# The last 64 of 256 tokens take their experts by gathered rows on VectorE, the other 192 stay dense

## The chip, the core and the metric

One core of a Trainium2 chip runs the whole program. The metric is the device time of one execution in microseconds (us), the median of three runs. Engines are named as in the profile: PE is TensorE's matmul side, PEld its weight loads, DVE is VectorE, ACT is ScalarE, POOL is GpSimd, SP is SyncE, which issues most of the DMAs.

## What is computed

Two model blocks run one after the other on 256 tokens of 2048 channels, in float32. The change touches the mixture of experts of the second block (`peer`), cut here to what matters:

```python
q = (xn @ w_pq).reshape(B, S, 8, 2, 128)
s1 = einsum('bshd,hnd->bshn', q[..., 0, :], sub_k1)   # 8 heads, 128 keys each
s2 = einsum('bshd,hnd->bshn', q[..., 1, :], sub_k2)
v1, i1 = top_k(s1, 16); v2, i2 = top_k(s2, 16)
vs, ci = top_k(v1[..., :, None] + v2[..., None, :], 16)      # 16 of 256 pairs
eidx = e1 * 128 + e2                                   # 16384 experts
gates = softmax(vs)
# per token: 8 heads x 16 experts = 128 (expert, gate) pairs
act = gelu(einsum('tkd,td->tk', expert_u[eidx], xn))
out = einsum('tk,tkd->td', act * gates, expert_v[eidx])
```

`expert_u` and `expert_v` are tables of 16384 rows of 2048 numbers, 128 MB each. The output of this stage is added to the residual, and a gated projection (`pg`) follows.

## The kernel before

The weights come as a stream of panels of 128 x 2048 numbers (1 MB), through a ring of two slots (`ring`), each panel as four quarters of 256 KB that SP issues (`refill`, L601). PE has the matmuls of nearly all stages in an order written out by hand, one block of code for each engine; the engines meet by semaphores.

Most panels go through a split into a high and a low part. ACT writes `whi` from the ring (`high_quarter`, L475, the activation of L484), DVE and POOL write `wlo`, the rest (`rests`, L491, the subtraction of L497: POOL the quarters 0 and 2, DVE 1 and 3; `rests_all`, L499, the same with all four on one engine, L505). `whi` and `wlo` have one buffer each, so quarter g of the next panel can be written once PE has used quarter g of this one (`quarter_used`). PE multiplies high by high, high by low and low by high, each in one pass of the float32r type.

The stage of the experts treats all 16384 experts as dense. Its parts in order of time:

- `pq` (16 panels): the queries. Then one panel `subk` gives the scores `s12`, which ACT copies from PSUM.
- `eu` (128 panels): `expert_u` times the tokens, by the split. The first 36 panels (`NARROW`) run as three matmuls of 256 columns per block of 128 channels (`project_split`, L676); the other 92 as one of 512 columns, with high and low tokens side by side, and one of 256 (`project_wide`, L705). ACT applies GELU. The result stays on chip as `A`, 128 tiles of 128 experts x 256 tokens.
- Beside the first panels of `eu`, DVE does the routing: `top16` (L2065) over the scores, the sums of pairs, `top16` again, then 48 `digit_part` steps (L2103), woven in with the rests of 12 panels (`DIGITS`), that look up the two key numbers of each pair. It ends with `place` and `weight` (`pk_et`, L2130). Until then POOL makes the rests of 20 panels (`OWN`).
- POOL then adds each gate to its place in a dense table of gates in DRAM (`gates`, zeroed long before), by indirect DMAs of 128 single numbers each: 8 heads x 2 halves of the tokens x 16 pairs (L2937 to L2945). After the last has landed it loads the table back, four tiles at a time (`gate_load`, L2949).
- `ev` (128 panels): `expert_v`. DVE multiplies a tile of `A` by its gates (`gate`, L2150), ACT copies it to a high tile, DVE subtracts for the low tile (`tile_rest`, L1810), PE adds 24 matmuls of 128 x 512 per panel into all eight PSUM banks (`accumulate_all`, L782: two blocks of tokens, three products, four quarters), and ACT, DVE and POOL split the panel as above. Tiles are made ready ahead of PE, in two buffers.
- Then the sums are turned back to channels (`turn_sums`, L812), added to the residual, and `pp` and `pg` end the program.

Of the kernel before, what the change touches and what calls it, by code (L numbers as in the profile page):

```python
# [60 lines left out]
OWN = 20  # L61
# [3 lines left out]
DIGITS = 12  # L65
NARROW = OWN + DIGITS + 4

# [14 lines left out]
def _runs():  # L82

    names, runs = list(PANELS) + [None], []
    for a, b in zip(names, names[1:]):
        first, end, split = PANELS[a], NPANELS if b is None else PANELS[b], a in SPLIT
# [17 lines left out]
SPLIT = ("cx", "cx2", "v", "v2", "o", "if", "ga", "gb1", "ga2", "gb0", "gb", "gc1", "merge", "wout", "up", "down", "in2", "wout2", "pq", "eu", "ev", "pg")  # L104
# [3 lines left out]
def split_index(n):  # L108

    return sum(min(n, end) - first for first, end, split in RUNS if split and first < n)  # L110


def is_split(n):
    return any(split and first <= n < end for first, end, split in RUNS)
# [13 lines left out]
XQ = {name: 4 * k for k, name in enumerate(("hn", "merged", "y", "eu"))}  # L128
# [110 lines left out]
def two_blocks_kernel(nc, xT, stream, params, consts, mixc, pT, pos, outT):  # L239
    ctx = ExitStack()  # L240
    with ctx:
# [16 lines left out]
        with nc.sbuf_tensor("parked", [P, 8192], F32) as parked:  # L258
            res2 = parked[:, KD * T:2 * KD * T]
        xhl = sb("xhl", [P, 2, KD * T], F32R)  # L260
# [15 lines left out]
        with nc.sbuf_tensor("mhl", [P, 2 * KD * T], F32R) as mhl:  # L276
# [3 lines left out]
        first_down, first_ev = ([first[:, k * T:(k + 1) * T] for k in range(2)]  # L280
                                for first in (within("first_down", 12288, 2 * T, F32R), within("first_ev", NK * T, 2 * T, F32R)))
# [6 lines left out]
        gates = nc.dram_tensor("gates", (NK * P * T, 1), F32, kind="Internal").ap()  # L288
        gate_rows = gates.rearrange("(p n) o -> p (n o)", p=P)
        gate_tiles = gates.rearrange("(e p t) o -> p e (t o)", p=P, t=T)  # L290
# [111 lines left out]
        A = area3(0, NK * T)  # L402
        q2 = area3(0, 16 * T)
        SCR = NK // 2 * T
# [12 lines left out]
        TAIL = NK * T  # L417
        pTs = area3(22 * T, 2 * T)
        place = area3(TAIL, T).bitcast(U32)
        weight = area3(TAIL + T, T)  # L420
        gate_ring = [area3(TAIL + (2 + 4 * k) * T, 4 * T) for k in range(2)]
        zeros = area2(29312, 2048)
# [6 lines left out]
        par_in, con_in, mix_in, pos_p_in, out_st = (sem(s) for s in ("par_in", "con_in", "mix_in", "pos_p_in", "out_st"))  # L429
# [7 lines left out]
        y_hi, y_lo, x_back = sem("y_hi"), sem("y_lo"), sem("x_back")  # L437
# [3 lines left out]
        res_parked, res_back = sem("res_parked"), sem("res_back")  # L441
        zeroed = sem("zeroed")
# [196 lines left out]
        def _(pe):  # L639
# [65 lines left out]
            def project_wide(n, p, i=None, tiles=None, middle=None):  # L705
# [3 lines left out]
                for g in range(4):  # L709
# [11 lines left out]
                    if middle and g == 1:  # L721
                        middle()
# [2436 lines left out]
```

## Time and profile before

| | us |
|---|---|
| median of three runs | 3596.76 (3595.84 to 3599.39) |
| the profiled execution, its span from the first to the last instruction | 3593.7 |
| its own time beside the span | no separate figure; the median of the runs is 3.1 above the span |
| PE busy | 3541.8 (99%) |
| DVE, ACT, POOL busy | 2191.9 (61%), 1785.1 (50%), 1885.4 (52%) |
| PE in `eu`, first to first matmul of `ev` | 2052.52 to 2776.65 |
| PE in `ev`, to the turning of the sums | 2776.65 to 3473.00 |

How to read it: the times within the span are microseconds from its start. A row of the timeline is a run of like instructions: start, length, engine, line, operation, written and read tile, count, and in brackets the idle time before it with what ended it. A row of a table by stretch gives for each engine the busy time and the number of instructions, then the clock that TensorE was granted (1.00 is 2.4 GHz, 0.50 is 1.2 GHz), the busy share of the 16 DMA engines, and GB/s. A busy PE is not a PE at its peak.

### The profile page before, as it was taken

Reading aid. Unit: us, or ns where it says so; the run is one execution under the profiler, and the core shown is the slowest. Engines: PE = TensorE matmul, PEld = TensorE weight load, DVE = VectorE, ACT = ScalarE, POOL = GpSimd, SP = SyncE. Lnnn points to the kernel's source line nnn. Section 1 sums busy time; section 2 is a strip of 40 time slices with the busy share of each in tenths; the row PEclk is TensorE's granted clock in tenths of the full one; section 3 lists DMA queues with packets and bytes.
Section 4 is the critical chain, followed back from the end, with each engine's and each line's share of the span. In section 5 each row is a group of like instructions: output and inputs, shape, how many; then the busy total and the mean of one; then the engine's idle time right before and its main releaser. Section 6 shows DMA issues by size and latency. Waiting matters only on the chain.

```text
span 3593.7 us, 71500 instructions
## 1 busy us (share of the span) xinstructions
PE 3541.8 (99%) x21668; PEld 3167.0 (88%) x21668; DVE 2191.9 (61%) x3512; ACT 1785.1 (50%) x3065; POOL 1885.4 (52%) x1357
## 2 busy tenths in 40 slices
PE   8999999999999999999999999999999999999999
PEld 6889998999888888888879999888888888888889
DVE  6779765656888885336646597555556433333355
ACT  1154464645444444556445556455555555555554
POOL 0037675555444444444145491888885555555534
PEclk9999999999999999999999999999999999999999
DMA  5454554665677755664435555888787776777755
GB/s 177 141 164 147 159 162 134 183 202 181 221 234 234 234 193 186 192 193 145 139 116 191 164 186 180 190 188 188 187 187 210 229 216 216 216 216 216 221 180 167
DMA packets 388760, 672.45 MB, mean 187 GB/s; under 512 B 75968, under 2 KB 76096, under 8 KB 386080
## 3 DMA queue, kind: packets, MB, share of 16 engines
q1 hardware_dynamic: 344304, 630.46, 56.2%
q0 software_dynamic: 44336, 40.39, 5.7%
q8 instruction: 75, 1.23, 0.1%
q14 instruction: 45, 0.37, 0.0%
HBM read 649.58 MB, written 21.10 MB: 187 GB/s over the span
## 4 chain that ended last, share of the span: by engine, by line
PE 80%; DVE 10%; issue 5%; DVEq 1%; ACT 1%; POOL 1%; DMA 0%; SPq 0%; ACTq 0%; POOLq 0%
PE ps L714 10%; PE ps L798 9%; PE ps L799 9%; PE ps L802 9%; PE ps L700 8%; PE ps L693 8%; PE ps L697 8%; PE ps L718 5%; PE ps L660 4%; DVE arena L1377 3%; DVE wlo L497 2%; DVE ps L1795 2%; DVE arena L1374 1%; DVE ps L1371 1%; PE ps L1126 1%
## 5 line engine op out<-in xcount | busy, mean ns | idle before, releaser
L484 ACT ACTIVATE whi<-ring 128x512 fp32r<-128x512 f32 x2208 | 1371.0, 631 | 1279.0 <-PE ps L802 437.1
L497 POOL TENSOR_TENSOR wlo<-ring,whi 128x512 fp32r<-128x512 f32 x714 | 950.0, 1332 | 1035.8 <-ACT whi L484 1035.0
L497 DVE TENSOR_TENSOR wlo<-ring,whi 128x512 fp32r<-128x512 f32 x702 | 602.2, 869 | 776.8 <-ACT whi L484 752.3
L714 PE MATMUL ps<-xhl,whi 128*128 128x512 f32 x2880 | 786.3, 394 | 0.0
L714 PEld LDWEIGHTS ps<-xhl,whi 128*128 128x128 f32 x2880 | 492.2, 189 | 66.1
L798 PE MATMUL ps<-whi,xhl 128*128 128x512 f32 x1360 | 529.0, 389 | 0.0
L799 PE MATMUL ps<-whi,xhl 128*128 128x512 f32 x1360 | 529.0, 389 | 0.0
L2944 POOL DMA_INDIRECT gates<-arena x256 | 422.4, 1650 | 150.3 <-issue 78.3
L718 PEld LDWEIGHTS ps<-xhl,wlo 128*128 128x128 f32 x2880 | 441.8, 189 | 63.6 <-DVE wlo L497 2.5
L718 PE MATMUL ps<-xhl,wlo 128*128 128x256 f32 x2880 | 458.3, 281 | 1.6 <-DVE wlo L497 1.6
L802 PE MATMUL ps<-wlo,xhl 128*128 128x512 f32 x1360 | 418.6, 389 | 0.0
L693 PE MATMUL ps<-xhl,whi 128*128 128x256 f32 x2432 | 398.3, 286 | 2.2 <-ACT xhl L558 1.4
L700 PE MATMUL ps<-xhl,wlo 128*128 128x256 f32 x2432 | 392.6, 284 | 4.9 <-POOL wlo L505 2.4
L697 PE MATMUL ps<-xhl,whi 128*128 128x256 f32 x2432 | 393.6, 284 | 1.6 <-DVE xhl L564 1.4
L505 DVE TENSOR_TENSOR wlo<-ring,whi 128x512 fp32r<-128x512 f32 x384 | 257.7, 692 | 222.6 <-ACT whi L484 222.4
L505 POOL TENSOR_TENSOR wlo<-ring,whi 128x512 fp32r<-128x512 f32 x212 | 284.4, 1368 | 151.5 <-ACT whi L484 148.5
L693 PEld LDWEIGHTS ps<-xhl,whi 128*128 128x128 f32 x2432 | 337.4, 192 | 5.4 <-ACT xhl L558 2.0
L700 PEld LDWEIGHTS ps<-xhl,wlo 128*128 128x128 f32 x2432 | 336.2, 192 | 6.6 <-POOL wlo L505 3.2
L697 PEld LDWEIGHTS ps<-xhl,whi 128*128 128x128 f32 x2432 | 336.9, 192 | 3.0 <-DVE xhl L564 2.9
L798 PEld LDWEIGHTS ps<-whi,xhl 128*128 128x128 f32 x1360 | 255.3, 188 | 53.0
L799 PEld LDWEIGHTS ps<-whi,xhl 128*128 128x128 f32 x1360 | 255.3, 188 | 52.9
L802 PEld LDWEIGHTS ps<-wlo,xhl 128*128 128x128 f32 x1360 | 255.3, 188 | 52.9
(261 smaller groups left out, 3744.4 us busy)
## 6 DMA issues: line engine op xcount, KB each, us to landing
ring<-stream SPq DMA_DIRECT2D x2380, 256.0 KB, 3.6
gates<-arena POOLq DMA_DIRECT2D x16, 1024.0 KB, 5.2
arena<-gates POOLq DMA_DIRECT2D x32, 512.0 KB, 6.2
gates<-arena POOLq DMA_INDIRECT x256
res<-xT SPq DMA_DIRECT2D x4, 512.0 KB, 8.0
res<-xT POOLq DMA_DIRECT2D x1, 2048.0 KB, 11.1
outT<-res POOLq DMA_DIRECT2D x1, 2048.0 KB, 9.8
parked<-outT POOLq DMA_DIRECT2D x1, 2048.0 KB, 10.4
```

Source lines behind the costliest of these rows:

```text
L484: act.activation(quarters(whi, g), quarters(ring[:, n % SLOTS, :], g), ACT.Copy).then_inc(w_hi, 1)
L497: eng.tensor_tensor(quarters(wlo, g), quarters(ring[:, n % SLOTS, :], g), quarters(whi, g).bitcast(F32), ALU.subtract).then_inc(done, 1)
L505: eng.tensor_tensor(quarters(wlo, g), quarters(ring[:, n % SLOTS, :], g), quarters(whi, g).bitcast(F32), ALU.subtract).then_inc((w_lo_pool ...
L693: pe.matmul(out, block(whi, k), hi[k], start=(k == 0), stop=False)
L697: pe.matmul(out, block(whi, k), lo[k], start=False, stop=False)
L700: mm = pe.matmul(out, block(wlo, k), hi[k], start=False, stop=(k == KD - 1))
L714: pe.matmul(ps[:, p % 4, :], block(whi, k), xhl[:, :, k * T:(k + 1) * T], start=(k == 0), stop=False, skip_group_check=True)
L718: mm = pe.matmul(ps[:, p % 4, 0:T], block(wlo, k), xhi[:, k * T:(k + 1) * T], start=False, stop=(k == KD - 1), skip_group_check=True)
L798: pe.matmul(ps[:, 4 * b + g, :], block(hi, b), whi[:, w], start=first, stop=False)
L799: pe.matmul(ps[:, 4 * b + g, :], block(lo, b), whi[:, w], start=False, stop=False)
L802: mm = pe.matmul(ps[:, 4 * b + g, :], block(hi, b), wlo[:, w], start=False, stop=end)
L2944: pool.indirect_dma_start(gates, bass.IndirectOffsetOnAxis(ap=place[:, c:c + 1], axis=0), weight[:, c:c + 1], None, compute_op=ALU.add).th ...
```

## The change

The tokens are parted: the first 192 (`TD`) stay dense in `eu` and `ev`, the last 64 (`TG`) take rows of the two tables.

- `eu` is no longer split. PE multiplies the ring's float32 panel by 192 columns of `nxe` in plain float32 (`project_plain`), 16 matmuls per panel. ACT, DVE and POOL have no high or low parts there; ACT still applies GELU. SP refills a quarter when PE has used it.
- After two panels of `eu` PE turns the normalised channels of the last 64 tokens into rows, twice, one copy on each half of the partitions (32 matmuls); ACT copies them to `xtm`.
- The routing is the same, its 48 digit steps without rests between them; at its end come the row numbers `row_u`, `row_v` and `own_weight` for the 64 tokens, each gather having 2 x 64 rows: for every token the pairs k and k + 8.
- POOL makes no rests in `eu`. From `pk_et` it issues the gate writes of the 192 tokens (8 x (16 + 8) = 192 indirect DMAs instead of 256), then 64 (`STEPS`) gathers of 128 rows of 8 KB from `expert_u` (1 MB each, new input `expert_rows`), in four buffers; from the fifth on each waits until DVE is done with the gather four before it. Then come the loads of the gate table.
- DVE reduces each gather against `xtm` (one `tensor_tensor_reduce` over 2048 columns, 64 in all) before it makes the first gated tiles for `ev`.
- `ev` runs 20 matmuls of 128 x 512 per panel instead of 24 (192 tokens in high and low fit three blocks of columns). ACT and POOL split its panels as before. DVE multiplies by gates and subtracts on 192 tokens, and after its first rest of every panel adds half a gathered `expert_v` row times its activation to the sums (`own_value_half`, 1024 columns, 128 in all). POOL issues a gather of `expert_v` rows after every second panel's rests, 64 in all.
- `turn_sums` turns the dense rows of 192 tokens and, by matmuls with `halves`, adds and turns the two halves of the 64.

The core of the diff, cut:

```diff
+TD = 192
+TG = T - TD
+HALF_K = TOPK // 2
+STEPS = PH * HALF_K
-OWN = 20
-DIGITS = 12
-NARROW = OWN + DIGITS + 4
 # SP
+                if split == 2:
+                    for q in range(4):
+                        if q < 3:
+                            sp.wait_ge(quarter_used, turn(i, 6, 3 * quarter_index(n - 2) + q + 1))
+                        else:
+                            sp.wait_ge(panel_done, turn(i, 2, n - 1))
+                        fill(n, q, i)
 # PE
+            def project_plain(j, i=None):
+                n, p = PANELS["eu"] + j, OUT["eu"] + j
+                pe.wait_ge(evac_done, turn(i, 4, p - 3))
+                for q in range(4):
+                    wait_landed(pe, n, q, i, 4)
+                    for k in range(4 * q, 4 * q + 4):
+                        mm = pe.matmul(ps[:, p % 4, 0:TD], slot(n, k), nxe[:, k * T:k * T + TD], start=(k == 0), stop=(k == KD - 1))
+                    mm.then_inc(quarter_used if q < 3 else panel_done, 1)
+            def accumulate_experts(n):
+                def one(k, i=None, first=False, end=False):
+                    pe.wait_ge(tile_lo, turn(i, 8, FT + 2 * k + 2))
+                    parts = first_ev if first else pair_tile[k % 2]
+                    hi, both, lo = parts[:, 0:P], parts[:, P:2 * P], parts[:, 2 * P:3 * P]
+                    for g in range(4):
+                        upper_ready(n + k, g, i, 4)
+                        pe.matmul(ps[:, g, :], hi, whi[:, w], start=first, stop=False)
+                        pe.matmul(ps[:, g, :], lo, whi[:, w], start=False, stop=False)
+                        pe.matmul(ps[:, 4 + g, :], both, whi[:, w], start=first, stop=False)
+                        quarter_ready(n + k, g, i, 4)
+                        pe.matmul(ps[:, g, :], hi, wlo[:, w], start=False, stop=end)
+                        mm = pe.matmul(ps[:, 4 + g, :], both, wlo[:, w], start=False, stop=end)
 # DVE
-            for j in range(DIGITS):
-                for g in range(4):
-                    rest_one(dve, PANELS["eu"] + OWN + 1 + j, g)
-                    digit_part(4 * j + g)
+            for k in range(48):
+                digit_part(k)
...
+            for k in range(STEPS):
+                rows = u_rows[k % 4]
+                dve.wait_ge(row_in[k % 4], row_before[k % 4] + 16 * (k // 4 + 1))
+                tell("own_step", dve.tensor_tensor_reduce(rows, rows, xtm, 1.0, 0.0, ALU.mult, ALU.add, own_act[:, k:k + 1]))
...
                 for k in range(1, 9):
                     gate(k + 1, i)
-                    tile_rest(k, A, FT, i, 8)
-                    rests(dve, PANELS["ev"] + k, i, 8)
+                    expert_tile(k, i)
+                    value_rest(k, 1, i)
+                    own_value_half(k - 1, i)
+                    value_rest(k, 3, i)
+            def own_value_half(t, i=None):
+                dve.wait_ge(row_in[t // 2 % 4], turn(i, 16, row_before[t // 2 % 4] + 16 * (t // 8 + STEPS // 4 + 1)))
+                dve.wait_ge(S["own_step"], turn(i, 8, STEPS + t + 1))
+                part = slice(t % 2 * 1024, (t % 2 + 1) * 1024)
+                N["own_step"].mark(stt(sums[t % 2], v_rows[t // 2 % 4][:, part], w, sums[t % 2], ALU.mult, ALU.add))
 # POOL
-            rests(pool, PANELS["eu"])
-            pool.wait_ge(w_lo_dve, 2 * split_index(PANELS["eu"] + 1))
-            rests_alone(PANELS["eu"] + 1, OWN)
+            def gather_u(k):
+                if k >= 4:
+                    pool.wait_ge(S["own_step"], k - 3)
+                pool.indirect_dma_start(u_rows[k % 4], None, expert_rows, bass.IndirectOffsetOnAxis(ap=row_u[:, k:k + 1], axis=0)) \
+                    .then_inc(row_in[k % 4], 16)
             pool.wait_ge(S["pk_et"], 1)
             for h in range(PH):
-                for b in range(2):
+                for b, count in enumerate((TOPK, HALF_K)):
                     if h:
-                        pool.wait_ge(scattered[b], 16 * TOPK * h)
+                        pool.wait_ge(scattered[b], 16 * count * h)
...
-            for b in range(2):
-                pool.wait_ge(scattered[b], 16 * TOPK * PH)
+            for k in range(STEPS):
+                gather_u(k)
+            for b, count in enumerate((TOPK, HALF_K)):
+                pool.wait_ge(scattered[b], 16 * count * PH)
             for q in range(2):
                 gate_load(q)
+            pool.wait_ge(S["own_step"], STEPS)
+            for k in range(2):
+                gather_v(k)
+            rests(pool, PANELS["ev"])
...
+            for j in range(1, NK):
                 rests(pool, PANELS["ev"] + j)
+                if j % 2 and 4 <= (j + 5) // 2 < STEPS:
+                    gather_v((j + 5) // 2)
+                if j % 4 == 0 and j // 4 + 1 < NK // 4:
+                    pool.wait_ge(S["gated"], j)
+                    gate_load(j // 4 + 1)
```

ACT's part: in `eu` it only applies GELU to each panel's 192 columns; near the end, after the panel third from last, it waits for the first gated tile, as before. It applies GELU to the 64 tokens' activations (`own_act`) after the last panel of `eu`.

## Rows read from the trace of the kernel before

**Rows 1.** Busy time by stretch, the stages pq, eu (three stretches), ev, end.

```profile
core 0: us, PE busy (x) PEld busy (x) DVE busy (x) ACT busy (x) POOL busy (x), PEclk, DMA share, GB/s
2052.00:2242.00 190.00, 189.99 (x1584) 189.79 (x1584) 164.20 (x468) 114.55 (x184) 104.19 (x80) 1.00 0.59 188
2242.00:2743.00 501.00, 501.00 (x2907) 440.11 (x2906) 291.99 (x445) 254.09 (x447) 422.35 (x256) 1.00 0.80 187
2776.00:3473.00 697.00, 697.00 (x3078) 577.33 (x3077) 278.90 (x513) 363.43 (x641) 356.94 (x286) 1.00 0.71 219
```

**Rows 2.** Timeline of PE: first matmuls of eu and of ev, turning of the sums.

```profile
2052.52 0.72 PE L693 MATMUL ps<-xhl,whi 128*128 128x256 f32 x4
...
2776.65 0.40 PE L798 MATMUL ps<-whi,first_ev 128*128 128x512 f32 x1
...
3473.00 3.66 PE L820 MATMUL ps<-con,arena 128*128 128x128 f32 x32
3476.49 0.81 PE L1343 MATMUL ps<-arena,ring 128*128 128x256 f32 x3
```

**Rows 3.** Timeline of PE: plain float32 matmuls of an early stage.

```profile
189.36 41.71 PE L660 MATMUL ps<-arena,ring 128*128 128x256 f32 x192
```

**Rows 4.** Timeline of DVE and POOL: the routing's end, the gate writes.

```profile
2158.39 1.41 DVE L2098 CAST arena<-arena 128x512 f32<-128x512 uint32 x1
2171.64 0.69 DVE L580 TENSOR_TENSOR wlo<-ring,whi 128x512 fp32r<-128x512 f32 x1 [11.85 <-ACT whi L484]
...
2242.33 1.97 POOL L2944 DMA_INDIRECT gates<-arena  x1 [72.07 <-DVE arena L1371]
...
2741.07 1.88 POOL L2944 DMA_INDIRECT gates<-arena  x1 [0.31 <-issue]
2746.98 1.63 POOL L2952 DMA_DIRECT2D arena<-gates  x2 [4.02 <-DMA gates<-arena]
```

**Rows 5.** What uses the gate table: durations ns min, median, max, first and last start.

```profile
L2944 POOL DMA_INDIRECT gates<-arena x256: 1542/1543/2073, 2242.3 to 2741.1; - x128
```

**Rows 6.** Busy time by stretch: full DMA queues, and PE after an idle spell.

```profile
8.00:18.00 10.00, 6.04 (x16) 4.53 (x16) 7.11 (x7) 5.10 (x7) 6.55 (x3) 0.91 1.05 406
2782.00:2790.00 8.00, 8.00 (x37) 6.64 (x36) 6.12 (x8) 4.41 (x8) 4.75 (x5) 1.00 0.99 389
...
16.00:18.00 2.00, 0.00 (x0) 0.00 (x0) 2.00 (x2) 1.10 (x3) 1.92 (x2) 0.54 1.07 437
...
20.00:22.00 2.00, 2.00 (x6) 1.60 (x5) 1.68 (x10) 0.00 (x0) 0.00 (x0) 0.50 0.18 73
```

**Rows 7.** DMA queues in 2782 to 2790: packets, MB, share of 16 engines; page, whole span.

```profile
q1 hardware_dynamic: 884, 1.62, 54.4%
q0 software_dynamic: 106, 1.47, 43.5%
...
q1 hardware_dynamic: 344304, 630.46, 56.2%
```

**Rows 8.** Timeline of POOL and DVE at the head of ev, where their operations overlap.

```profile
2780.99 2.99 POOL L497 TENSOR_TENSOR wlo<-ring,whi 128x512 fp32r<-128x512 f32 x2 [3.33 <-ACT whi L484]
2784.39 1.30 POOL L497 TENSOR_TENSOR wlo<-ring,whi 128x512 fp32r<-128x512 f32 x1 [0.41 <-ACT whi L484]
...
2781.45 1.37 DVE L497 TENSOR_TENSOR wlo<-ring,whi 128x512 fp32r<-128x512 f32 x1 [0.46 <-ACT whi L484]
2782.98 1.55 DVE L497 TENSOR_TENSOR wlo<-ring,whi 128x512 fp32r<-128x512 f32 x1 [0.15 <-ACT whi L484]
2784.46 1.51 DVE L1371 TENSOR_TENSOR arena<-arena 128x256 f32 x1
2786.09 0.42 DVE L1371 TENSOR_TENSOR xhl<-arena,xhl 128x256 fp32r<-128x256 f32 x1
```

**Rows 9.** Groups by line and shape, DVE and POOL: count, busy us, mean ns.

```profile
L1377 DVE SCALAR_TENSOR_TENSOR arena<-arena 128x1024 f32<-128x1024 f32 x16 | 19.6, 1225 | 14.9 <-ACT arena L2247 14.5
L497 POOL TENSOR_TENSOR wlo<-ring,whi 128x512 fp32r<-128x512 f32 x254 | 335.1, 1319 | 334.4 <-ACT whi L484 334.4
```

More of the change, by code:

```diff
@@ L2142, in _ @@
[L2142 to L2147 removed]
+            L(tt(turned.rearrange("p (h k) -> p h k", k=16), c3, gsum.unsqueeze(2).to_broadcast([P, 16, 16]), ALU.mult))
+            L(dve.tensor_copy(weight[:, 0:P], turned[:, 0:P]))
+            in_halves(own_weight, turned, high)
+            in_halves(weight[:, P:TD], turned, low)
@@ L2150, in gate @@
+            for h in range(2):
+                tell("own_step", dve.memset(sums[h], 0.0))
             def gate(k, i=None):
@@ new lines, in value_rest @@
+            def value_rest(k, g, i=None):
+                n = PANELS["ev"] + k
+                dve.wait_ge(w_hi, turn(i, 32, 4 * split_index(n) + g + 1))
+                dve.tensor_tensor(quarters(wlo, g), quarters(ring[:, n % SLOTS, :], g), quarters(whi, g).bitcast(F32),
+                                  ALU.subtract).then_inc(w_lo_dve, 1)
+            dve.wait_ge(evac_done, OUT["eu"] + 2)
+            for k in range(2):
+                gate(k)
+            expert_tile(0)
+            rests(dve, PANELS["ev"])
@@ L2787, in _, with expert @@
-            turns = (NK - NARROW) // 4 - 1
-            with act.Fori(0, turns) as i:
-                N["ex_act"].enter(i, 4)
-                for j in range(NARROW, NARROW + 4):
-                    expert(j, i)
-                N["ex_act"].leave(turns)
+                tell("route_copied", fn(s12[:, g * BANK:(g + 1) * BANK], ps[:, 4 + g % 4, :], ACT.Copy))
+            def expert(j, i=None):
+                act.wait_ge(panel_done, turn(i, 4, PANELS["eu"] + j + 1))
+                c = A[:, j * TD:(j + 1) * TD] if i is None else A[:, bass.ds(i * (4 * TD) + j * TD, TD)]
+                evac.link(fn(c, ps[:, j % 4, 0:TD], ACT.Gelu_apprx_tanh))
@@ new lines, in experts @@
+            def experts(e, end):
+                with act.Fori(0, (end - e) // 4) as i:
+                    evac.enter(i, 4)
+                    for j in range(e, e + 4):
+                        expert(j, i)
+                    evac.leave((end - e) // 4)
+            assert OUT["eu"] % 4 == 0
+            for j in range(2):
+                expert(j)
+            for c in range(4):
+                act.wait_ge(S["route_pe"], c + 8)
+                tell("route_copied", fn(xtm[:, c * BANK:(c + 1) * BANK], ps[:, 4 + c, :], ACT.Copy))
@@ L2793, in _ @@
+            for j in (2, 3):
+                expert(j)
+            experts(4, 24)
+            act.wait_ge(S["pk_g"], 1)
+            tell("route_act", fn(cval, cval, ACT.Exp))
+            experts(24, 52)
+            act.wait_ge(S["pk_et"], 1)
+            experts(52, NK - 4)
             for j in range(NK - 4, NK):
+                if j == NK - 1:
+                    high_parts(act, PANELS["ev"])
                 expert(j)
```

317 lines of the change are left out of this document (181 added, 136 removed).

## The prediction

> **What bounds the kernel now.** I read the stretches first, then PE's timeline, then the engines that the change loads. In the stages of the experts PE is busy without a gap: 190.0 of 190, 501.0 of 501 and 697.0 of 697 us [rows 1], while DVE and ACT are busy about half the time. The reader is to see there that PE sets the pace, and that the DMA engines are already at a share of 0.6 to 0.8. PE's timeline gives the lengths: `eu` 2052.5 to 2776.65, 724 us, and `ev` 2776.65 to 3473.0, 696 us or 5.44 a panel [rows 2]. POOL's writes of the gates fill 2242 to 2743 and are hidden under `eu`: 256 of them, 1.95 us from one to the next, and the last has landed 30 us before PE turns to `ev` [rows 2, 4].
>
> **The change, part by part.** The sum is made against the profiled span, 3593.7; the median of the runs stands 3.1 above it.
>
> PE in `eu`. 192 plain matmuls of 256 columns took 41.71 us, 0.217 each (the profile counts two instructions for one float32 matmul) [rows 3]; 32 instructions of 128 columns took 3.49, 0.109 [rows 2]. Half-way between, 192 columns cost 0.163. A panel has 16 x 2: 5.22 us, 128 of them 668. Turning the 64 tokens adds 64 instructions of 0.109, 7 us. Left to itself, PE would leave `eu` at 2052.5 + 675 = 2727.5, 49 earlier than now. The change hides much more under this stage than the old one did, so this end doesn't decide.
>
> When POOL can start. The routing's last cast ends at 2159.8, then DVE waits 11.85 us for ACT and weaves its 48 digit steps with rests [rows 4]. All of this waiting and weaving goes. Without its place behind the rests of the first panel the routing starts about 1 us earlier; 48 steps of 512 elements at 0.72 (0.69 and the gap to the next) make 34.6; about 25 small operations at the end cost 6 to 7. So `pk_et` comes at 2200 instead of 2242. The 192 writes take 192 x 1.85 (the median of 1.54 and the gap of 0.31) to 192 x 1.95: 354 to 375 [rows 4, 5]. With DVE idle meanwhile I take 365: they end at 2565.
>
> The gathers of `expert_u`. No row shows a gather of 8 KB rows, so their price is bounded by what the DMA engines carried with full queues. At 2565 PE has 162.5 / 5.22 = 31 panels to go; two of them lie in the ring, but two panels of `ev` will be fetched behind them. So 31 panels and 64 gathers, 95 x 1.049 = 99.6 MB, must come in before the last gather and the last panel both are there. Two stretches with full queues carried 406 and 389 GB/s, and the best 2 us carried 437 [rows 6]; from the share that the stream's small packets took over the whole span, 630.46 MB in 0.562 of 3593.7 us, the engines would be full at 312 [rows 7]. The second stretch is nearest, a POOL transfer of long rows beside the stream, where the two got 184 and 203 GB/s [rows 7]. I take 395: 252 us. The ends are 228 (437) and 319 (312). POOL's own issue (64 x 1.95 = 125 us) and DVE's 64 reductions (2.3 each by the step from 512 to 1024 columns, 147 us) [rows 4, 9] lie beside that. The last gather lands at 2565 + 252 = 2817, where PE alone would have been done at 2727: the stage that hid POOL's queue no longer does.
>
> To the first matmul of `ev`. POOL loads gates only behind its last gather, DVE makes the first gated tile only behind its last reduction. Chain: reduction 2.3, clearing the sums and gating 1.8, ACT's first tile and first quarter of `whi` about 1.5: 6 us. PE has been idle and comes back at half clock: after the idle spell that ends near 19, its granted clock was 0.50 until 22 [rows 6]; I count 3 us. So `ev` begins at 2826, 49 later than now.
>
> PE in `ev`. 20 matmuls for 24 make 4.53 us a panel where the trace has 5.44. But DVE and POOL are new on the path. When both work, each waits for the other: POOL's second subtraction ends at 2783.98 and DVE's, begun at 2782.98, ends 0.55 later; POOL's third ends at 2785.69, 1.16 after that, and DVE's of 256 elements 0.28 later, although 512 elements take 0.69 and 256 take 0.42 alone [rows 4, 8]. So they take turns, 1.16 for POOL's and about N / 0.96 GHz for DVE's. Per panel the turns sum up to: POOL 2 x 1.16; DVE 2 x 0.55, gating 0.22, low tiles 0.15 and 0.08, the own half 1.08 (1.225 alone [rows 9]): 4.95. That is already over PE's 4.53. DVE's queue is in order, so it also pays its starts: alone its six operations need 3.47, less some 0.28 where one starts under the end of another, 3.19; each POOL operation holds it up 1.08 to 1.10 (1.51 - 0.42 [rows 8]), 2.16. Sum 5.35 a panel, and I take that. Its ends are 4.95 and 6.07 (all alone durations in a row: 3.47 + 2 x 1.30). The transfers, 1.05 + 0.52 + 0.10 MB a panel, need 4.2 at 395 GB/s and 5.35 at 312: hidden below DVE. `ev` lasts 128 x 5.35 = 685, 11 less than now, though a sixth of PE's work is gone.
>
> The page "SBUF — State Buffer" of the Trainium skill (section "SBUF: two separate sides") says that DVE and GpSimd share one port pair, held for the full instruction, so that the loser blocks completely. Rows 8 agree on the blocking, but show less than the full duration held; by the page's wording the panel would cost the upper end, 6.07, and `ev` 777 us.
>
> Edges. POOL issues four gathers (4 x 1.95) and a reload of 2 MB among its rests for the first two panels, and PE waits for these: 6. At the end DVE adds the last half (1.2) before it copies the sums, and turning takes 80 instructions instead of 32: 5. Fewer zeroes to write, fewer rests before `eu`: under PE's work, nothing.
>
> Sum: + 49 + 6 - 11 + 5 = + 49. Span 3643, median 3646.
>
> **Rivals.**
> - *PE paces `ev`* (faster). If the pair of DVE and POOL packs better than their rows say, the panel falls to 4.53: 128 x 0.82 = 105 less, 3541. For it: today `ev` shows almost no waiting of PE with both at work. Against: the turns alone sum to 4.95. It decides from a panel of 4.97 us, below which the change as a whole gains. Chance 0.17.
> - *The DMA engines are full at 312* (slower): the gathers end 67 us later, 3713. For it the share of 0.71 at 219 GB/s [rows 1]; against it rows 6. Chance 0.14.
> - *Gathers are served first.* With 8 KB against 2 KB a turn the stream gets a fifth: the gathers end at 2777, but PE has fetched 16 panels by then and needs 15 x 5.22 after: it leaves `eu` at 2855, 3675. Against: 184 to 203 above [rows 7]. Chance 0.10.
> - *DVE and POOL add up in full*, 6.07 a panel, + 92: 3738. Against: rows 8. Chance 0.09.
>
> **How the numbers follow.** The forecast itself, gathers past the end of `eu` and `ev` paced by DVE's turns, gets 0.50: 3646, by itself 3600 to 3695. The predicted time is that of this case. The range reaches to 3560 and 3730: it leaves out most of the first rival and the last. A measurement of this kernel can tell about 0.2% (7 us) from no change. Faster: 0.17, and 0.03 for the forecast with panels near 4.95. Same: 0.06. Slower: the rest, 0.74.
>
> **What the profile would show.** Gate writes from 2200 at 1.85 to 1.95; gathers from about 2565; PE in 5.2 us panels of `eu` until then, slower after, and idle before the first `ev` matmul at about 2826; DMA near 395 GB/s in between. In `ev` PE waits in each panel, DVE busy or blocked nearly always, own halves of 1.2 to 2.4 us. I am wrong if the gathers are done while PE is still in `eu` (the DMA price), if `ev` panels are below 5.0 (the turns), or if gathers take POOL or DVE longer than their bytes.

## The result and the profile after

The changed kernel takes 3657.2 us (3655.67 to 3658.15, four runs), the kernel before 3596.94 on the same chip: a ratio of 1.0168 (95% interval 1.0154 to 1.0183), slower by 60.3 us. The forecast was 3646, slower by 49. The profiled execution has a span of 3655.9, 62.2 above that of before.

The page of the changed kernel, its 40 slices of 91 us (rows as on any page: tenths of busy time, then the DMA engines' share and GB/s):

```profile
PE 3415.1 (93%) x20692; PEld 3078.7 (84%) x20692; DVE 2373.0 (65%) x3386; ACT 1445.8 (40%) x2544; POOL 1835.6 (50%) x1341
...
PE   8999999999999999999999999999449888888899
...
DVE  6779756556888884346456790000771899999985
...
DMA  5455554665666756654346569999997999999965
GB/s 174 140 164 152 156 162 133 198 192 174 222 224 221 220 189 186 194 175 150 125 135 198 171 202 201 202 202 215 415 414 268 309 310 309 315 310 310 310 220 167
```

PE did 127 us less work (3541.8 before) and the kernel is longer all the same. Two places show where that went: the two slices in which PE has a 4 and the DMA engines carry 415 GB/s (the gathers of `expert_u`), and the row of 8s in `ev`, where DVE has the 9s instead.

The stretches that answer to [rows 1]: `eu` beside the gate writes, `eu` beside the gathers, `ev`.

```profile
core 0: us, PE busy (x) PEld busy (x) DVE busy (x) ACT busy (x) POOL busy (x), PEclk, DMA share, GB/s
2192.00:2547.00 355.00, 355.00 (x2187) 355.00 (x2186) 0.00 (x0) 30.22 (x74) 294.85 (x192) 1.00 0.91 202
2560.00:2740.00 180.00, 89.11 (x456) 72.53 (x456) 131.09 (x114) 4.63 (x14) 53.37 (x57) 1.00 1.02 415
2900.00:3500.00 600.00, 523.54 (x2238) 415.92 (x2239) 582.84 (x672) 309.92 (x557) 419.41 (x308) 1.00 0.91 312
```

The timeline of PE (it answers to [rows 2]): `eu` begins, the 64 tokens are turned (x64), PE starves one quarter of a panel at a time, the gathers are over, `ev` begins, the sums are turned.

```profile
2050.13 10.57 PE L761 MATMUL ps<-arena,ring 128*128 128x192 f32 x64
2060.62 3.71 PE L1408 MATMUL ps<-con,arena 128*64 128x128 f32 x64
...
2646.72 1.57 PE L761 MATMUL ps<-arena,ring 128*128 128x192 f32 x8 [1.60 <-DMA ring<-stream]
2649.89 1.57 PE L761 MATMUL ps<-arena,ring 128*128 128x192 f32 x8 [1.60 <-DMA ring<-stream]
...
2757.01 1.57 PE L761 MATMUL ps<-arena,ring 128*128 128x192 f32 x8 [1.05 <-DMA ring<-stream]
2759.32 78.27 PE L761 MATMUL ps<-arena,ring 128*128 128x192 f32 x480 [0.74 <-DMA ring<-stream]
2837.29 0.53 PE L867 MATMUL ps<-whi,first_ev 128*128 128x512 f32 x1
...
3532.07 0.29 PE L891 MATMUL ps<-con,arena 128*128 128x128 f32 x1
```

So `ev` begins 60.6 us later than before (2837.29 against 2776.65), lasts 694.8 instead of 696.4, and what follows takes 123.8 instead of 120.7. These three differences, + 60.6, - 1.6 and + 3.1, are the 62.2 of the spans.

What POOL issued, from the views of these lines (durations ns min, median, max, first and last start): the gate writes, the gathers of `expert_u`.

```profile
L3094 POOL DMA_INDIRECT gates<-arena x192: 1543/1545/1672, 2191.3 to 2546.8; - x192
...
L3076 POOL DMA_INDIRECT arena<-expert_rows,arena x32: 936/936/996, 2548.6 to 2740.2; - x32
L3076 POOL DMA_INDIRECT parked<-expert_rows,arena x32: 933/936/938, 2551.2 to 2746.6; - x32
```

From the fifth on, one gather follows another every 3.17 us. In that time the stream brings the quarter that PE then multiplies in 1.57 us, and PE waits 1.60 for the next. The share of each queue while this lasts (2600 to 2740: packets, MB, share of the engines; q0 carries POOL's transfers, q1 the stream):

```profile
q0 software_dynamic: 6368, 46.39, 80.3%
q1 hardware_dynamic: 6366, 11.59, 21.7%
```

The two queues have the same number of packets, to 2 in 6366. The gathers' packets are four times as long (8 KB against 2 KB, each queue with some short ones), so they get 331 GB/s and the stream 83. When the last gather has landed (2757), PE still has 15 panels to do and does them at its own pace, 78 us; the DMA engines carry 240 GB/s then. What PE lost is first of all the wait: 100.8 us of the whole execution for the stream at this line (from the page: busy us, mean ns, then the idle time before it).

```profile
L761 PE MATMUL ps<-arena,ring 128*128 128x192 f32 x4096 | 683.0, 328 | 100.8 <-DMA ring<-stream 100.8
```

Beside the wait, a quarter that begins after one takes 1.57 us instead of 1.30 (78.27 for 60 quarters): 64 of them, 17 us. Where PE never waits it needs 670 us for `eu` (2053.96 to 2723.91 in the run with spread gathers below); here it took 787, 117 more.

In `ev`, steady state, two panels of DVE's timeline and what POOL did beside it:

```profile
3065.66 2.32 DVE L1464 SCALAR_TENSOR_TENSOR parked<-arena,parked 128x1024 f32<-128x1024 f32 x1
3067.91 0.68 DVE L2271 TENSOR_TENSOR wlo<-ring,whi 128x512 fp32r<-128x512 f32 x1
3068.51 1.89 DVE L1458 TENSOR_TENSOR arena<-arena 128x192 f32 x1
...
3072.34 1.27 DVE L1464 SCALAR_TENSOR_TENSOR parked<-arena,parked 128x1024 f32<-128x1024 f32 x1
...
3074.14 0.34 DVE L1458 TENSOR_TENSOR arena<-arena 128x192 f32 x1
...
3065.60 1.30 POOL L517 TENSOR_TENSOR wlo<-ring,whi 128x512 fp32r<-128x512 f32 x1 [0.75 <-ACT whi L504]
3067.05 1.80 POOL L3083 DMA_INDIRECT arena<-stream,arena  x1
3068.87 2.66 POOL L517 TENSOR_TENSOR wlo<-ring,whi 128x512 fp32r<-128x512 f32 x2
```

The half row of 1024 columns takes 1.27 us alone and 2.32 when it starts beside POOL's subtraction: 1.05 more. The gating takes 0.34 alone and 1.89 at the other place, where it ends 0.20 after the first of POOL's two subtractions (3068.87 and half of 2.66): 1.55 more. The subtraction that DVE ran beside POOL's issue of a gather at 3067.05 kept its length, 0.68; whether the issue has a part in the hold-up of the gating, which begins before POOL's record of the subtraction, is not shown. DVE has hardly a gap (582.84 of 600 us busy), and two panels repeat every 10.76 us, 5.38 a panel. The waits of 2900 to 3500 agree:

```profile
ACT whi L504 <- PE ps L872: 263.3, 386, 2.0
...
PE ps L867 <- DVE pair_tiles L1458: 77.6, 56, 1.4
ACT whi L504 <- DMA ring<-stream: 25.8, 40, 1.3
```

PE waits for DVE's low tile; nobody waits long for the DMA engines, though their share is 0.91. Whether these are off the path all the same was one of the questions for the runs.

### The profile page after: what moved, and what is told of

Read it like the earlier page. It is cut to its first block, busy times and chain, and to the rows that moved or that the text cites. A ratio compares the mean times of both kernels' runs of the same rounds, so it can differ in the third digit from the quotient of the medians.

```text
span 3655.9 us, 67105 instructions
## 1 busy us (share of the span) xinstructions
PE 3415.1 (93%) x20692; PEld 3078.7 (84%) x20692; DVE 2373.0 (65%) x3386; ACT 1445.8 (40%) x2544; POOL 1835.6 (50%) x1341
## 3 DMA queue, kind: packets, MB, share of 16 engines
q0 software_dynamic: 51504, 166.19, 14.2%
## 4 chain that ended last, share of the span: by engine, by line
PE 58%; DVE 22%; issue 9%; DMA 6%; DVEq 2%; ACT 1%; POOL 1%; SPq 0%; ACTq 0%; POOLq 0%
PE ps L761 16%; PE ps L728 6%; PE ps L721 6%; PE ps L725 6%; DMA ring<-stream 6%; PE ps L688 4%; DVE arena L1458 4%; DVE wlo L2271 4%; DVE parked L1464 4%; DVE arena L1464 2%; PE ps L838 2%; PE ps L839 2%; PE ps L842 2%; DVE wlo L517 2%; DVE ps L1882 1%
## 5 line engine op out<-in xcount | busy, mean ns | idle before, releaser
L504 ACT ACTIVATE whi<-ring 128x512 fp32r<-128x512 f32 x1696 | 1059.1, 631 | 1085.9 <-PE ps L872 296.1
L761 PE MATMUL ps<-arena,ring 128*128 128x192 f32 x4096 | 683.0, 328 | 100.8 <-DMA ring<-stream 100.8
L761 PEld LDWEIGHTS ps<-arena,ring 128*128 128x128 f32 x4096 | 663.8, 190 | 119.8 <-DMA ring<-stream 111.9
L517 DVE TENSOR_TENSOR wlo<-ring,whi 128x512 fp32r<-128x512 f32 x450 | 426.2, 965 | 387.0 <-ACT whi L504 362.6
L742 PE MATMUL ps<-xhl,whi 128*128 128x512 f32 x1408 | 384.5, 394 | 0.0
L1458 DVE TENSOR_TENSOR arena<-arena 128x192 f32 (+11 forms) x361 | 321.1, 903 | 14.0 <-ACT arena L2372 6.7
L728 PE MATMUL ps<-xhl,wlo 128*128 128x256 f32 x1856 | 299.9, 284 | 4.6 <-POOL wlo L525 2.1
L742 PEld LDWEIGHTS ps<-xhl,whi 128*128 128x128 f32 x1408 | 240.7, 189 | 32.4
L721 PEld LDWEIGHTS ps<-xhl,whi 128*128 128x128 f32 x1856 | 257.7, 192 | 5.4 <-ACT xhl L578 2.3
L728 PEld LDWEIGHTS ps<-xhl,wlo 128*128 128x128 f32 x1856 | 256.7, 192 | 6.2 <-POOL wlo L525 2.8
L725 PEld LDWEIGHTS ps<-xhl,whi 128*128 128x128 f32 x1856 | 257.5, 193 | 3.0 <-DVE xhl L584 2.9
L746 PEld LDWEIGHTS ps<-xhl,wlo 128*128 128x128 f32 x1408 | 215.9, 189 | 32.3 <-DVE wlo L517 2.5
L1464 DVE SCALAR_TENSOR_TENSOR parked<-arena,parked 128x1024 f32<-128x1024 f32 x128 | 226.8, 1771 | 0.0
L746 PE MATMUL ps<-xhl,wlo 128*128 128x256 f32 x1408 | 224.2, 281 | 1.6 <-DVE wlo L517 1.6
```

What stands on the lines that cost most here:

```text
L504: act.activation(quarters(whi, g), quarters(ring[:, n % SLOTS, :], g), ACT.Copy).then_inc(w_hi, 1)
L517: eng.tensor_tensor(quarters(wlo, g), quarters(ring[:, n % SLOTS, :], g), quarters(whi, g).bitcast(F32), ALU.subtract).then_inc(done, 1)
L721: pe.matmul(out, block(whi, k), hi[k], start=(k == 0), stop=False)
L725: pe.matmul(out, block(whi, k), lo[k], start=False, stop=False)
L728: mm = pe.matmul(out, block(wlo, k), hi[k], start=False, stop=(k == KD - 1))
L742: pe.matmul(ps[:, p % 4, :], block(whi, k), xhl[:, :, k * T:(k + 1) * T], start=(k == 0), stop=False, skip_group_check=True)
```

## The experiments

Two questions had rival answers. For `eu`: do the gathers cost so much because they take four fifths of the engines while they last (theory Q), because they come last in POOL's queue (O), or by their bytes wherever they lie (B)? For `ev`: is the pace of 5.38 set by DVE and POOL taking turns (T), by the DMA engines at 310 GB/s (M), or by DVE's own work (D)? Each kernel below is the changed kernel with one edit, unless it says otherwise; the ratio is against the kernel before, on the same chip. The diffs are cut to the lines that matter: counts of semaphores and, for half rows, the row numbers are left out.

**Spread the gathers of expert_u between the gate writes.**

```diff
                         pool.indirect_dma_start(gates, ..., compute_op=ALU.add).then_inc(scattered[b], 16)
-            for k in range(STEPS):
-                gather_u(k)
+                        writes += 1
+                        if writes % 3 == 0:
+                            gather_u(writes // 3 - 1)
```

> POOL issues one gather of expert_u after every third gate write, instead of all 64 behind the 192 writes; nothing else differs from the changed kernel. Theory Q (queue share): while gathers are outstanding without a pause, their 8 KB rows take four fifths of what the DMA engines carry (331 of 414 GB/s in 2548 to 2757), the stream gets the rest and PE starves in eu. Spread out, one gather falls on 3 x 1.85 + 0.94 = 6.5 us, 1.05 MB beside 1.3 MB of stream, 360 GB/s: below what the queues carried. PE should then leave eu when it would alone, 2054 + 128 x 5.22 = 2722, the gathers be done near 2610, and ev begin at 2725 to 2735 instead of 2837: 3657 less 105, so 3545 to 3560. Theory B (bytes): 67 MB of gathers cost their bytes wherever they lie: no change, 3657 within 10. Between: if each single gather starves the stream for its own 3 us and the ring's two panels do not cover that, PE loses part of 100 us again: 3600.

Measured: 3547.4 us, ratio 0.9865 (0.9849 to 0.9882). This is 110 us faster than the change as it was, and faster than the kernel before. The stretch of the gathers (columns as in the stretches above), and from PE's timeline the first matmul of `ev`:

```profile
2195.00:2700.00 505.00, 504.93 (x3107) 504.63 (x3106) 140.41 (x122) 39.72 (x103) 428.99 (x250) 1.00 1.03 328
```

```profile
2725.84 0.47 PE L867 MATMUL ps<-whi,first_ev 128*128 128x512 f32 x1 [1.93 <-ACT whi L504]
```

PE is busy for 504.93 of 505 us while the same 67 MB come in. Theory B falls. The DMA share is 1.03 here and nothing waits: a share near 1 is no proof of a bound. The end of the gathers was forecast badly: from 2200.8 to 2710.6 a gather came every 8.1 us, not every 6.5. I had left out the gap of 0.30 behind each gather, and 40 of the 192 writes took 2 to 3.6 us instead of 1.55. The last one landed just before PE left `eu`; PE waited 1.93 us for the first parts of `ev`.

**The same gathers first, the gate writes behind them.**

```diff
+            for k in range(STEPS):
+                gather_u(k)
             for h in range(PH):
...
-            for k in range(STEPS):
-                gather_u(k)
```

> POOL issues all 64 gathers of expert_u first and the 192 gate writes behind them; nothing else differs from the changed kernel. Theory Q (the gathers in one unbroken row starve the stream of four fifths): the row only moves, from 2548 to 2757 to 2191 to 2400, and PE loses the same 100 us there; eu ends at 2825 to 2840 as before, the writes (355 us, to 2757) lie under it, and the time is 3645 to 3660. Theory O (order: the harm is that the gathers come last in POOL's queue, so late that no eu is left to hide them): with 2400 as their end 60 panels of eu are left to catch up, PE leaves eu at 2722, the writes end at 2757 with the gate loads 6 us later, ev begins at 2768: 3657 less 70, 3590.

Measured: 3660.85, ratio 1.0177 (1.016 to 1.0194). `ev` begins at 2843.4. The row of gathers has moved 350 us forward, and PE's wait has moved with it and kept its size (waits of 2100 to 2850):

```profile
PE ps L761 <- DMA ring<-stream: 101.9, 64, 1.7
```

Theory O falls: an early place in the queue gives nothing back, since PE has no slack in `eu` in which to make up what it lost.

**Half rows.** To see whether a queue's share goes by the length of its packets, each gather was issued as two of 4 KB rows.

```diff
-                pool.indirect_dma_start(u_rows[k % 4], None, expert_rows, ...row_u[:, k:k + 1]...)
+                for part in range(2):
+                    w = slice(part * 1024, (part + 1) * 1024)
+                    pool.indirect_dma_start(u_rows[k % 4][:, w], None, half_rows, ...row_half[part][:, k:k + 1]...)
```

> Each gather of expert_u is issued as two gathers of half rows, 4 KB instead of 8 KB a row; bytes, buffers, order and DVE's reductions stay. Theory P (the DMA engines serve their queues packet by packet, so a queue's share goes by the size of its packets): stream at 2 KB against 4 KB gets a third of 414, 138 GB/s instead of 83; the gathers take 1.05 / 276 = 3.8 us each, 2548 to 2791, and the stream brings 32 panels meanwhile, nearly all that eu still needs. PE leaves eu near 2800 instead of 2837: 3620 (3612 to 3632). Theory F (the share has to do with POOL's queue or with four gathers in flight, not with the rows' length): gathers again every 3.17 us, the stream again at 83 GB/s, 3657 within 8.

Measured: 3634.6, ratio 1.0105 (1.0088 to 1.0122). Packets, MB and shares, 2580 to 2740:

```profile
q0 software_dynamic: 11757, 42.82, 67.7%
q1 hardware_dynamic: 11759, 21.42, 35.7%
```

Again as many packets of one queue as of the other, and now the stream has a third of the bytes, 134 GB/s instead of 83; PE's wait for it falls from 101 to 43.8 us. Theory P holds. The time is 15 us above the 3620 expected, 3 above its range: the engines carried 402 GB/s, not 414, so the last gather was in only at 2804, and now PE ran out of `eu` (at 2797) before the gathers did. It sat idle for 14.2 us, and its granted clock was 0.50 from 2811 to 2814.

**All rests of ev on DVE.**

```diff
                     expert_tile(k, i)
+                    value_rest(k, 0, i)
                     value_rest(k, 1, i)
                     own_value_half(k - 1, i)
+                    value_rest(k, 2, i)
                     value_rest(k, 3, i)
 # POOL
-                rests(pool, PANELS["ev"] + j)
```

> In ev DVE makes all four rests of a panel (from the second panel on) and POOL none; POOL has only its gathers and loads there. Nothing else differs from the changed kernel. Theory T (turns on a shared port pace ev): DVE's six operations cost 3.19 us a panel alone, two rests more at 0.61 make 4.4, and with POOL's two operations gone nothing holds it up; PE's own 4.53 becomes the bound. Panel 4.55 to 4.7 instead of 5.38, so 3657 less 128 x 0.75 = 3560 (3548 to 3575), and DVE's gating at 0.3 and half row at 1.2 to 1.3 each time. Theory M (the DMA engines set ev's pace at 310 GB/s, a share of 0.9): the bytes are the same, so no change, 3657 within 7. Theory D (DVE is the bound by its own work and POOL does not hold it up): two operations more at 0.61, 6.6 us a panel, 3813.

Measured: 3588.0, ratio 0.9979 (0.9968 to 0.9989). DVE got two more operations a panel, and the kernel became 69 us faster. The groups of DVE, 2900 to 3400 (count, busy us, mean ns, idle before), and the wait of ACT:

```profile
L2271 DVE TENSOR_TENSOR wlo<-ring,whi 128x512 fp32r<-128x512 f32 x416 | 270.5, 687 | 34.7 <-ACT whi L504 34.6
L1464 DVE SCALAR_TENSOR_TENSOR parked<-arena,parked 128x1024 f32<-128x1024 f32 x104 | 133.1, 1280 | 0.0
L1458 DVE TENSOR_TENSOR arena<-arena 128x192 f32 x104 | 36.7, 353 | 0.0
```

```profile
ACT whi L504 <- DMA ring<-stream: 150.3, 88, 4.1
```

The half row is down to 1280 ns from 1792, the gating to 353 from 1072 (their means in `ev` of the changed kernel): each operation at its length alone. D falls, and so does M in its plain form: the same bytes, 347 GB/s now. But the gain is 69 and not 97. A panel takes 4.85 us, and ACT waits 150 us in 500 for the stream, where it waited 26 in 600. A new wait has taken the place of the old one.

**Leave out the additions of the expert_v rows.**

```diff
-                ...stt(sums[t % 2], v_rows[t // 2 % 4][:, part], w, sums[t % 2], ...)
+                ...stt(sums[t % 2][:, 0:8], v_rows[t // 2 % 4][:, part][:, 0:8], w, sums[t % 2][:, 0:8], ...)
```

> The addition of the gathered expert_v rows is left out except for 8 of each half's 1024 columns, so the last 64 tokens lack most of their sum; the gathers stay, and so do all waits. Theory T (turns): DVE's turn of 1.08 goes, the turns sum to 3.9 and PE's 4.53 is the bound: 3657 less 128 x 0.8 = 3555 (3548 to 3570), while the DMA engines then carry 1.67 MB per 4.55 us, 365 GB/s. Theory M (the DMA engines are the bound of ev at 310 GB/s): no change, 3657 within 7.

Measured: 3581.1, ratio 0.9955 (0.9939 to 0.997), 26 us above what theory T gave. `ev` takes 620.5 us and the engines carry 349 GB/s, both as in the run above, and ACT waits 82 us in 500 for the stream: M falls here too, and the same second bound shows from the other side. Its timeline also gives the price of one meeting as plainly as it can be had, an operation of 8 columns alone and beside POOL's subtraction, 1.04 us apart (DVE's rows, then POOL's):

```profile
3100.44 0.21 DVE L1464 SCALAR_TENSOR_TENSOR parked<-arena,parked 128x8 f32<-128x8 f32 x1
...
3105.25 1.25 DVE L1464 SCALAR_TENSOR_TENSOR parked<-arena,parked 128x8 f32<-128x8 f32 x1
...
3105.13 1.35 POOL L517 TENSOR_TENSOR wlo<-ring,whi 128x512 fp32r<-128x512 f32 x1 [0.50 <-ACT whi L504]
```

DVE's operation ends at 3106.50, 0.02 after POOL's: it was held until POOL's was through.

**Leave out the gathers of expert_v**, as the kernel is, with one rest on POOL, and with none. In all three the gather's `indirect_dma_start` in `gather_v` and DVE's wait for `row_in` are gone; the last one has the edit of the rests above as well, and the middle one this (there POOL's rest of a panel also waits for DVE's of the panel before, 280 us in 500; DVE is busy for 485.84 of them, as with two, 487.06):

```diff
                     value_rest(k, 1, i)
                     own_value_half(k - 1, i)
+                    value_rest(k, 2, i)
                     value_rest(k, 3, i)
 # POOL
-                rests(pool, PANELS["ev"] + j)
+                rest_one(pool, PANELS["ev"] + j, 0)
```

> The gathers of expert_v are left out with the waits for them; DVE still adds half a row per panel, from whatever its buffers hold, so the sums of the last 64 tokens are meaningless. POOL's and DVE's rests stay as in the changed kernel. Theory T (turns on the shared port pace ev): DVE's and POOL's operations are the same, the panel stays at 5.38 and the time at 3657 within 10. Theory M (DMA engines pace it): with 1.15 MB instead of 1.67 a panel, PE's 4.53 becomes the bound, 3657 less 105 = 3552.

> The gathers of expert_v are left out, so the sums of the last 64 tokens are meaningless, and POOL makes one rest of an ev panel (quarter 0) and DVE three. The same without gathers and with two rests on POOL took 680.3 us for ev (5.31 a panel, 3640.3 in all), with none on POOL 585.5 (4.57, 3548.8). By the prediction's sum, each POOL operation holds DVE up 1.08 and each rest costs DVE 0.61: 3.19 + 0.61 + 1.08 = 4.88 a panel, ev 625 to 632, 3588 (3582 to 3596). If one POOL operation a panel finds room between DVE's operations without a loss, PE's 4.57 stays the bound: 3549.

> All four rests of an ev panel on DVE, and the gathers of expert_v left out as well, so the sums of the last 64 tokens are meaningless. With the rests on DVE but the gathers kept, the panel came to 4.83 us (3588), ACT waited for the stream, and the DMA engines carried 347 GB/s. Theory N (the next bound behind the turns is the DMA engines, at about 348 GB/s): with 1.15 MB a panel they need 3.3 us, and the panel falls to PE's 4.53 to 4.6: 3588 less 128 x 0.26 = 3555 (3545 to 3562). Theory V (the next bound is DVE's own 4.4 with its waits, or ACT): no change, 3588 within 7.

| rests on POOL | `ev`, us | a panel | time | ratio (interval) |
|---|---|---|---|---|
| two | 680.3 | 5.31 | 3640.3 | 1.0118 (1.0101 to 1.0135) |
| one | 616.3 | 4.82 | 3581.8 | 0.9957 (0.9943 to 0.9971) |
| none | 585.5 | 4.57 | 3548.8 | 0.9868 (0.9852 to 0.9884) |

Stretch 2900 to 3400 with two and with none:

```profile
2900.00:3400.00 500.00, 442.36 (x1890) 348.60 (x1888) 487.06 (x567) 262.88 (x472) 267.47 (x214) 1.00 0.72 217
```

```profile
2900.00:3400.00 500.00, 500.00 (x2208) 414.01 (x2207) 482.90 (x884) 307.69 (x553) 15.02 (x28) 1.00 0.80 253
```

With a third of the bytes gone the panel is still 5.31: the DMA engines do not set the pace of `ev` in the changed kernel, the turns do. (It came 17 us below the 3657 expected. The expectation allowed 10; the panel with the gathers, 5.43 on the average of `ev`, has 0.1 that goes with them; through what, no run tells.) Each operation taken from POOL gives time back until PE is busy for 500.00 of 500 us, at 4.57.

**Both edits together.** The code of the two diffs above.

> The two edits that each gained by themselves, together: one gather of expert_u after every third gate write (3547.4 alone, 110 less than the changed kernel's 3657.2) and all four rests of an ev panel on DVE (3588.0 alone, 69 less). They lie in different stages. If each removes a wait of its own stage, they add up: 3657 - 110 - 69 = 3478 (3465 to 3490). If one merely hands the wait to the other stage: 3547 or more.

Measured: 3474.7, ratio 0.9654 (0.9638 to 0.967), 3 us from the sum of the two gains. They belong to different stages and add up. `ev` lasts 622.5, and ACT's wait for the stream is there again.

**And half rows of expert_v.** The second bound could be the bytes (theory C) or the bursts (S).

```diff
-                if j % 2 and 4 <= (j + 5) // 2 < STEPS:
-                    gather_v((j + 5) // 2)
+                if 8 <= j + 5 < 2 * STEPS:
+                    half_v(j + 5)
```

> The kernel with both edits (gathers of expert_u between the gate writes, all ev rests on DVE; 3474.7), with each gather of expert_v issued as two of half rows, 4 KB a row, one after every panel instead of a whole one after every second. There ev takes 622 us, 4.86 a panel, and ACT waits for the stream. Theory S (bursts: while a gather of 8 KB rows is outstanding the stream is served one packet for one, a fifth, for 3 us, more than the ring's two panels cover; on average the engines have room): with 4 KB rows and half the burst PE's 4.57 (measured without the gathers) comes near: 3475 less 128 x 0.15 to 0.28, 3440 to 3456. Theory C (capacity: 348 GB/s is what the engines carry of this mix, mostly 2 KB packets of the stream): nothing gained, 3475 within 7, or some more as 4 KB packets take more of the engines' time.

Measured: 3448.4, ratio 0.9594 (0.9578 to 0.961). `ev` takes 591.6 us, 4.62 a panel, with the engines at 363 GB/s:

```profile
2760.00:3320.00 560.00, 560.00 (x2473) 463.11 (x2472) 536.96 (x989) 339.07 (x617) 202.20 (x147) 1.00 1.00 363
```

So 348 GB/s was no ceiling, and theory S holds: the same bytes in shorter packets and smaller, more even pieces gave 26 us back (ACT still waits 57 us in 400 for the stream). Which of the two helped more, the length of the packets or the even dealing, this run does not tell. This version is 148 us faster than the kernel before, where the change as written is 60 slower.

## Why the prediction came out as it did

The direction and the range were right: slower, 11 us beyond the forecast, within 3560 to 3730. But one of its steps was wrong, and the rival to that step came true instead; that the sum still came out near was in part luck.

- *PE in `eu`*: 5.20 to 5.22 a panel, as said (480 instructions in 78.27, 15 panels). Turning the 64 tokens took 3.71, not 7: these instructions write 64 partitions each (128*64 in their row) and took 0.058, not the 0.109 of [rows 2]. Why is open.
- *The routing and the gate writes*: the first write starts at 2191.3, not 2200. I took the writes at 365 us, between 354 and 375; they took 1.86 each, 357, near the lower bound. So the gathers began at 2548.6 instead of 2565.
- *The gathers* — the step that failed. I shared 395 GB/s between the queues as if it did not matter who is served first, and let all 95 units of 1 MB end at 2817. The total was 5% low (415). The division was not: the gathers were all in at 2757, and PE, not a gather, was late. What I held against the rival, that the two queues got 184 and 203 GB/s in [rows 7], was an average over a stretch in which the transfer ended half-way. The same 8 us of the kernel before in two halves, 2782 to 2786 and 2786 to 2790 (packets, MB, share):

```profile
q0 software_dynamic: 95, 1.43, 84.1%
q1 hardware_dynamic: 98, 0.19, 12.4%
...
q1 hardware_dynamic: 786, 1.43, 96.4%
q0 software_dynamic: 11, 0.05, 3.0%
```

  While POOL's long rows are there, 95 packets go against 98, and the stream has an eighth of the bytes. When they are through, the stream has nearly everything. The trace of before held the rule; the mean over 8 us hid it. The page "DMA: Bandwidth & Descriptors" of the Trainium skill (section "Queues, rings and completion order") says that each DMA engine goes round the queues for which it has work and drains a whole packet from one before it turns to the next. I did not weigh it; the rows just shown, and 6368 packets against 6366 in the changed kernel, agree with queues served in turn. What the page calls a packet holds several descriptors, so it need not be what the profile counts as one; how many an engine takes at a turn, equal counts over microseconds do not show.
- *Which rival it was*: "gathers are served first", given 0.10. It put PE's leaving `eu` at 2855: PE's own end of 2727.5, and a loss of 212 us of gathers less the 16 panels that PE does meanwhile, 128. That loss does not hang on when the gathers begin (the wait was 101.9 with the gathers first, 100.8 with them last). With the 415 GB/s measured the same sum gives 202 us of gathers, still 16 panels, and a loss of 119, and with 670 us for `eu` itself PE leaves at 2839; it left at 2837.3.
- *The luck*: the forecast's own step, worked with the measured start of 2548.6, the 415 GB/s and that 670, has 97 units to bring in and ends at 2794; with its 9 us of chain and clock `ev` would begin at 2803, 34 before it did. Gathers begun 16 us earlier than forecast and a total rate above it hid most of the error, so the forecast, 2826, lay 11 us off and the rival's 2855 lay 18. The mechanism was the rival's all the same: its chance of 0.10 was too low.
- *The chain and the clock before `ev`*, 6 and 3 us, did not appear before `ev`: DVE had gated the first tiles by 2763, and PE came straight from `eu` at full clock. Half clock came later, in the first panels of `ev`: PE sat idle for 1.8 us before 2847.9 and again before 2851.2, waiting for ACT's `whi`, and in the three stretches of 4 us from 2848 its granted clock was 0.81, 0.50 and 0.84; from 2860 it was 1.00 again. The chain belongs to a kernel in which the gathers end last, as the half-row run showed (14.2 us idle and 3 us at half clock).
- *The panel of `ev`*: 5.38 measured, 5.35 forecast from 3.19 of DVE's own and two hold-ups of 1.08. The runs bear out the parts: six operations at their lengths alone when POOL is quiet, and 5.31, 4.82 and 4.57 a panel for two, one and no operations of POOL. For one the same sum gives 4.88; at none PE is the bound. The hold-up of a single meeting is 1.05 (half row), 1.04 (8 columns) or 1.55 (gating) in the rows shown. On the average it is 1.04: DVE's records of a panel add up to 5.59 us in the changed kernel and to 3.51 with neither gathers nor rests on POOL (means of 2900 to 3300), 2.08 for two operations of POOL.
- *By the page's wording*: the page "SBUF — State Buffer" of the Trainium skill (section "SBUF: two separate sides") says that of a GpSimd operation that reads SBUF and a DVE operation with two SBUF inputs the one that starts first has the shared pair of ports for the whole instruction, while the other blocks. The prediction read [rows 8] as less than that, and made 6.07 a panel of the page. Both were wrong; the traces agree with the page on the hold. A DVE operation that is held up ends when POOL's subtraction has ended and DVE's own columns have gone by: 0.02 us after it with 8 columns, 0.20 with 192, 1.08 with 1024 in the rows shown, and 0.55 with 512 in [rows 8]. All 37 half rows and 35 gatings that were held up in 2900 to 3300 of the changed kernel do so, to some hundredths. Which of the two starts first the records do not settle: the gating's begins 0.36 before POOL's and is held all the same. What runs under POOL's operation is only the fixed part of DVE's own, some 0.20 (the length with 8 columns). The 6.07 added all lengths alone in a row, so it counted that part, and the 0.28 by which DVE's operations overlap each other, on top. Without them it is 3.19 + 2 x (1.30 - 0.20) = 5.39, an estimate from these rows, where 5.38 was measured.
- *DMA in `ev`*, "hidden below DVE": right for this kernel (the gathers left out change the panel by 0.1), but 0.5 us below it lies the next bound, the bursts of 8 KB rows, at 4.85. The prediction had PE's 4.53 and the turns' 4.95 there and no bursts.
- *Rival 1*, PE pacing `ev` at 4.53: the changed kernel is far from it, for the reason given (the turns sum to more). The run with neither gathers nor POOL shows 4.57.
- *Edges*: the first five panels took 33 us, 6 more than five of 5.38, as forecast (the half clock just named, not forecast there, is part of it); the tail 3.1 more instead of 5.

In sum: + 61 for the start of `ev` where + 49 was forecast, - 2 for `ev` with its edge where - 5 was (- 11 and + 6), + 3 for the tail where + 5 was.

## What to carry to other kernels

When two queues meet, look at packets and not at bytes: here the queues got through the same number of packets, so a gather of 8 KB rows cut a stream of 2 KB pieces to a fifth. A large background transfer should be dealt out in pieces that the stream's buffer covers; the same 64 gathers cost 101 us of waiting in one row, first or last, and nothing between the gate writes. On two engines that hold each other up, count the meetings, not only the work, and price each by the length of the other engine's operation: DVE with four subtractions was faster than DVE with two and POOL with two.

## What the runs showed of the hardware

- While both queues have work, they are served the same number of packets: 6368 against 6366 packets with 8 KB rows, 11757 against 11759 with 4 KB rows.
- The price of smaller pieces in this mix: 402 GB/s with half rows against 414.
- PE idle for 1.60 us in every 3.17, for 200 us, kept a granted clock of 1.00; one idle spell of 14.2 us was followed by 0.50 for 3 us, and two of 1.8 us within 5 us, at the head of `ev`, by 0.81, 0.50 and 0.84 over 12 us.
- A two-input DVE operation that meets a POOL subtraction ends at POOL's end plus the time of its own columns; only its fixed 0.20 us runs under POOL's operation.
- POOL needs 0.94 us to issue a gather of 128 rows and 1.55 for a write that adds 128 numbers; the 1.95 that I took for the gathers was that of the writes with their gap. Beside `ev`'s work the same gather took 1.76 (median), and 1.22 where DVE's half rows were cut to 8 columns, so part of it goes with DVE's work; the rest is open.
- A DMA share of 1.03 with PE busy for 504.93 of 505 us (the spread gathers) and one of 0.96 with ACT waiting for the stream (all rests on DVE): the share does not tell a bound from a full queue.
